# A decoder layer on eight cores: rope tables in quarters, two buffers for the residual load, LN2, gate and LN3 in another order, output stores on GpSimd's queue

## What was changed

The rope tables are computed in four chunks of 1024 instead of two of 2048, and the rotation reads the chunk keys instead of a key that nothing wrote. The residual load has two buffers, in the place where the second gate buffer was, and the gate keeps one buffer. In each tile LN2's steps alternate (main 0, main 1, post 0, main 2, ...), the gate of all four token blocks comes next, and LN3 with the store of all four comes last. The output store is issued by GpSimd instead of SyncE.

```diff
-    HT = 2048
+    HT = 1024
...
-    for h in range(2):
+    for h in range(4):
...
-                     reads=[("ps", ba), "tabs"], writes=[("t1", st_)])
+                     reads=[("ps", ba)] + [("tab", "C", h_) for h_ in range(4)], writes=[("t1", st_)])
...
-    xr = [sb("xr0", [128, D], F32, 198 * KB)]
+    xr = [sb("xr0", [128, D], F32, 198 * KB), sb("xr1", [128, D], F32, 217 * KB)]
...
-    gtmp = [sb("gtmp%d" % i, [128, D], F32, 213 * KB + 4 * KB * i) for i in range(2)]
+    gtmp = [sb("gtmp0", [128, D], F32, 213 * KB)]
...
-            P.op("sp", lambda e, i=i: e.dma_start(out=xr[0][:], in_=x_d[128 * i:128 * (i + 1), :]),
-                 writes=[("xr", 0)], dma=True, lane=("xr", 0))
+            xj = i % 2
+            P.op("sp", lambda e, i=i, xj=xj: e.dma_start(out=xr[xj][:], in_=x_d[128 * i:128 * (i + 1), :]),
+                 writes=[("xr", xj)], dma=True, lane=("xr", xj))
...
-        def gate_tt(tt, Tt=Tt, sg=sg, sp_=sp_, x1=x1, par=par):
+        def gate_a(tt, Tt=Tt, sg=sg, sp_=sp_, x1=x1, par=par):
             i = 4 * Tt + tt
-            st_ = tt % 2
-            bg_, bp_ = 4 * st_, 4 * st_ + 2
+            st_ = 0
+            bg_, bp_ = 4 * (tt % 2), 4 * (tt % 2) + 2
...
+
+        def gate_b(tt, Tt=Tt, x1=x1, par=par):
+            i = 4 * Tt + tt
             ln_norm(x1, par, tt)
             ln_affine(x1, par, tt, "ln3_g", "ln3_b")
-            o = P.op("sp", lambda e, i=i, tt=tt: e.dma_start(out=out_d[128 * i:128 * (i + 1), :], in_=x1[:, tt, :]),
+            o = P.op("pool", lambda e, i=i, tt=tt: e.dma_start(out=out_d[128 * i:128 * (i + 1), :], in_=x1[:, tt, :]),
                      reads=[("x1", par, tt)], writes=[("out", i)], dma=True, lane=("o", par, tt))
             P.final_waits.append(o.idx)
 
-        for tt in range(4):
-            ln2_main(tt)
+        ln2_main(0)
+        ln2_main(1)
         ln2_post(0)
+        ln2_main(2)
         ln2_post(1)
-        gate_tt(0)
+        ln2_main(3)
         ln2_post(2)
         ln2_post(3)
-        gate_tt(1)
-        gate_tt(2)
-        gate_tt(3)
+        for tt in range(4):
+            gate_a(tt)
+        for tt in range(4):
+            gate_b(tt)
```

More of the change, by code:

```diff
@@ L255, in build @@
     e0 = 146 * KB
-    HT = 2048
+    HT = 1024
     pos_i = sb("pos_i", [128, HT], I32, e0)
[L258 to L263, removed]
+    pos_f = sb("pos_f", [128, HT], F32, e0 + 4 * KB)
+    ang = sb("ang", [128, HT], F32, e0 + 8 * KB)
+    a2 = sb("a2", [128, HT], F32, e0 + 12 * KB)
+    ki = sb("ki", [128, HT], I32, e0 + 16 * KB)
+    rr = sb("rr", [128, HT], F32, e0 + 20 * KB)
+    tt_ = sb("tt_", [128, HT], F32, e0 + 24 * KB)
     C1 = 6.28125
     C2 = TWO_PI - C1
-    for h in range(2):
+    for h in range(4):
         cs = slice(h * HT, (h + 1) * HT)
@@ L297, in build @@
                 P.op("act", lambda e, tab=tab, cs=cs: e.activation(out=tab[:, cs], in_=rr[:], func=AF.Sin, scale=ropec[:, 1:2]),
-                     reads=["rr", "ropec"], writes=[("tab", id(tab), h)])
+                     reads=["rr", "ropec"], writes=[("tab", "S", h)])
             else:
                 P.op("act", lambda e, tab=tab, cs=cs: e.activation(out=tab[:, cs], in_=rr[:], func=AF.Sin),
-                     reads=["rr"], writes=[("tab", id(tab), h)])
+                     reads=["rr"], writes=[("tab", "C", h)])
     P.fence()
@@ L382, in build @@
                 P.op("dve", lambda e, st_=st_, ba=ba, cs=cs: e.tensor_tensor(out=t1[st_][:], in0=ps[:, ba, :], in1=TC[:, cs], op=ALU.mult),
-                     reads=[("ps", ba), "tabs"], writes=[("t1", st_)])
+                     reads=[("ps", ba)] + [("tab", "C", h_) for h_ in range(4)], writes=[("t1", st_)])
                 P.op("dve", lambda e, st_=st_, bb=bb, cs=cs: e.tensor_tensor(out=t2[st_][:], in0=ps[:, bb, :], in1=TS[:, cs], op=ALU.mult),
-                     reads=[("ps", bb), "tabs"], writes=[("t2", st_)])
+                     reads=[("ps", bb)] + [("tab", "S", h_) for h_ in range(4)], writes=[("t2", st_)])
                 P.op("pool", lambda e, st_=st_, dest=dest, cs=cs: e.tensor_tensor(out=dest[:, cs], in0=t1[st_][:], in1=t2[st_][:], op=ALU.add),
@@ L735, in stB_main @@
                          reads=[("CT", i, k), ("ring", so[k])], writes=[("ps", b0 + hf)])
-            P.op("dve", lambda e, tt=tt, b0=b0: e.scalar_tensor_tensor(
-                out=x1[:, tt, :].rearrange("p (a b) -> p a b", a=2), in0=xr[0][:].rearrange("p (a b) -> p a b", a=2), scalar=ALPHA,
+            P.op("dve", lambda e, tt=tt, b0=b0, xj=xj: e.scalar_tensor_tensor(
+                out=x1[:, tt, :].rearrange("p (a b) -> p a b", a=2), in0=xr[xj][:].rearrange("p (a b) -> p a b", a=2), scalar=ALPHA,
                 in1=ps[:, b0:b0 + 2, :], op0=ALU.mult, op1=ALU.add),
-                reads=[("xr", 0), ("ps", b0), ("ps", b0 + 1)], writes=[("x1", par, tt)])
+                reads=[("xr", xj), ("ps", b0), ("ps", b0 + 1)], writes=[("x1", par, tt)])
             ln_norm(x1, par, tt)
```

## What the kernel has to compute

```python
def reference(x, p, positions, w_in, ...):          # x (8, 4096, 1024) f32
    h = x @ w_in                                    # [q | k | v | u | z]
    q = _partial_rope(q, positions); k = _partial_rope(k, positions)
    attn = _dilated_attention(q, k, v)              # (window, dilation) = (128,1), (512,4), (2048,16)
    gm = _chunked_gmlp(gelu(u), gelu(z), ln_z_g, ln_z_b, w_s, b_s)
    x = LN1(ALPHA * x + concat(attn, gm) @ w_o)
    a = _causal_dwconv(x @ w_ff_a, conv_w, conv_b)  # width 3
    x = LN2(ALPHA * x + (gelu(a) * (x @ w_ff_b)) @ w_ff_down)     # 2816 wide
    x = LN3(ALPHA * x + sigmoid(x @ w_ple_gate + b_ple_gate) * (p @ w_ple_in))
    return x
```

## The kernel as it stood

| | before |
|---|---|
| time, median of 2 runs | 3761.98 us (3748.9 to 3775.06) |
| the profiled execution: its own time | 3636.14 us |
| the profiled execution: span of the slowest core | 3634.6 us |
| TensorE matmul busy | 2471.9 us (68%) |
| VectorE busy | 1258.0 us (35%) |
| ScalarE busy | 1166.8 us (32%) |
| GpSimd busy | 1023.1 us (28%) |
| mean granted TensorE clock, by core | 0.765 to 0.775 of full speed |

### One profiled run, no edit

How to read it: one execution, slowest core, us unless ns; L and a number is a source line. 1 busy time by engine, 2 the same in 40 slices (tenths; PEclk the granted TensorE clock), 3 DMA queues, 4 the chain that set the end, 5 groups by cost and what they waited for, 6 DMA issues and landing times.

```text
span 3634.6 us, 43308 instructions; the slowest of 8 cores (3611.9 to 3634.6 us)
## 1 busy us (share of the span) xinstructions
PE 2471.9 (68%) x13680; PEld 1268.0 (35%) x13680; DVE 1258.0 (35%) x2093; ACT 1166.8 (32%) x1806; POOL 1023.1 (28%) x1059
## 2 busy tenths in 40 slices
PE   0387885877877856649649468387486496494693
PEld 0235634635635622214323233133233133242331
DVE  7122121122222212225344443453453453444434
ACT  1103303303403445524233332342342342333323
POOL 0142232233242234440330330421411402403304
PEclk9985585586586567869869789688788698697796
DMA  1634034015023020044235144143242342341440
GB/s 32 92 34 37 7 31 40 1 18 59 1 24 53 1 38 1 1 137 137 61 122 138 45 142 134 52 138 103 80 135 78 101 128 69 119 139 47 136 122 23
DMA packets 192877, 259.69 MB, mean 71 GB/s; under 512 B 85520, under 2 KB 92304, under 8 KB 191760
## 3 DMA queue, kind: packets, MB, share of 16 engines
q1 hardware_dynamic: 109968, 216.97, 19.6%
q0 software_dynamic: 82688, 39.96, 10.1%
HBM read 280.03 MB, written 38.80 MB: 88 GB/s over the span
## 4 chain that ended last, share of the span: by engine, by line
PE 42%; DVE 18%; ACT 15%; issue 10%; POOL 7%; DMA 6%; SPq 1%; DVEq 1%; ACTq 0%; POOLq 0%
PE ps L802 8%; PE ps L774 8%; PE ps L350 8%; PE ps L505 5%; PE ps L477 5%; POOL PT L495 4%; DVE lnst L558 4%; PE ps L827 3%; ACT L561 2%; DVE cacc L787 2%; DVE cacc L790 2%; ACT PT L481 2%; ACT cacc L784 2%; DVE x L845 2%; DMA xs<-x 2%
## 5 line engine op out<-in xcount | busy, mean ns | idle before, releaser
L774 PE MATMUL ps<-CC,ring 128*128 128x512 bf16 x2816 | 636.7, 384 | 5.6 <-DVE gT L795 2.4
L693 POOL TENSOR_TENSOR x<-x,lnp_ln_g 128x1024 f32<-128x1024 f32 x96 | 225.4, 2348 | 901.4 <-PE ps L702 560.6
L774 PEld LDWEIGHTS ps<-CC,ring 128*128 128x128 bf16 x2816 | 270.6, 99 | 368.9 <-issue 74.0
L505 PE MATMUL ps<-PT,VB 128*128 128x32 bf16 (+1 forms) x2520 | 294.5, 296 | 146.9 <-POOL PT L495 115.4
L350 PE MATMUL ps<-XT,wbuf 128*128 128x512 bf16 x1280 | 306.2, 405 | 71.8 <-DMA wbuf<-w_in 71.8
L802 PE MATMUL ps<-ring,gT 128*128 128x512 bf16 x1408 | 323.1, 392 | 35.8 <-DVE gT L795 21.7
L481 ACT ACTIVATE PT<-ps 128x512 bf16<-128x512 f32 x344 | 202.2, 593 | 401.9 <-PE ps L477 401.2
L732 PE MATMUL ps<-ring,CC 128*128 128x512 bf16 x512 | 154.7, 463 | 250.7 <-DMA ring<-tape 225.4
L495 POOL TENSOR_TENSOR PT<-PT,mL 128x512 bf16<-128x512 bf16 x148 | 171.7, 1160 | 450.4 <-ACT PT L481 444.0
L477 PE MATMUL ps<-Qt,Kt 64*128 64x32 bf16 (+1 forms) x2520 | 269.4, 264 | 0.0
L505 PEld LDWEIGHTS ps<-PT,VB 128*128 128x128 bf16 x2520 | 194.7, 136 | 212.9 <-issue 207.9
(11 more groups left out here) (102 smaller groups left out, 2938.4 us busy)
## 6 DMA issues: line engine op xcount, KB each, us to landing
ring<-tape SPq DMA_DIRECT2D x672, 256.0 KB, 2.7
xr<-x SPq DMA_DIRECT2D x32, 512.0 KB, 3.9
out<-x SPq DMA_DIRECT2D x32, 512.0 KB, 2.6
xs<-x POOLq DMA_DIRECT2D x32, 256.0 KB, 3.8
tape<-w_ff_a POOLq DMA_DIRECT2D x22, 256.0 KB, 23.8
tape<-w_ff_b POOLq DMA_DIRECT2D x22, 256.0 KB, 23.9
tape<-w_ff_down POOLq DMA_DIRECT2D x22, 256.0 KB, 26.7
wbuf<-w_in POOLq DMA_DIRECT2D x12, 256.0 KB, 4.9
```

The costliest lines, as they stand in the source:

```text
L505: P.op("pe", lambda e, accb=accb, acols=acols, vbt=vbt, hh=hh, pt=pt, pos=pos, N=N, first=first, last=last: e.matmul(ps[:, accb, acols], l ...
L693: P.op("pool", lambda e: e.tensor_tensor(out=x1[:, tt, :], in0=x1[:, tt, :], in1=lnp[gname][:], op=ALU.mult), reads=[("x1", par, tt), ("ln ...
L774: P.op("pe", lambda e, bank=bank, slot=slot, kc=kc, tok0=tok0: e.matmul(ps[:, bank, :], lhsT=ring[slot][:, 128 * kc:128 * (kc + 1)], rhs=C ...
```

## Timing with the edit

Run time went down by 5.7%.

| | before | after |
|---|---|---|
| time, median | 3705.2 us (10 runs) | 3435.98 us (11 runs, 3433.03 to 3439.67) |
| ratio after to before | | 0.9432, 95% interval 0.9413 to 0.9451 |
| the profiled execution: its own time | 3636.14 us | 3435.39 us |
| the profiled execution: span of the slowest core | 3634.6 us | 3433.5 us |
| mean turn (W_a start to W_a start), slowest core | 254.9 us | 226.6 us |

The kernel before takes about 3435.98 / 0.9432 = 3643 us by that ratio.

The account below looks back on a forecast made before the run. The prediction took the turn between 512-token tiles as the bound, with stores in SyncE's queue delaying W_o weights. It subtracted 182 us for seven turns and 5 for the tail: 3762 - 187 = 3575 us, range 3490 to 3650.

Parts of the forecast that it names:

- The stores block the weights: At the tile turn, stores in SyncE's in-order queue delay W_o weights; TensorE's 30.11 us wait (225.4 us over the run) nearly goes.
- Not all of it is gained, since the chain passes to VectorE and then GpSimd: At the turn, only part of TensorE's W_o wait is gained, about 26 us per turn, as VectorE then GpSimd take over.
- GpSimd's row of 47 us: From LN3's first affine near 2321 us, passes 37.6, stores 2.2, p loads 2.2, last load and transposes 5; W_a near 2368.
- About 26 us for each of 7 turns, 182 us: W_a begins near 2368 instead of 2394.74 us, about 26 us for each of 7 turns, 182 us.
- The tail, perhaps 5 us: At the last tile's tail, a further gain of perhaps 5 us.
- The double x buffer adds nothing: The double-buffered x load lies inside the VectorE and GpSimd chain at the turn and adds nothing.
- The rope change is worth zero: In the rope tables, twice the instructions halve only the last 2.0 us sine and pay some overhead: zero.
- The level, 3575 us in a range of 3490 to 3650: Whole kernel: 3762 - 187 = 3575 us, range 3490 to 3650; faster by over 2% given 0.90.
- The other side, stores that hold GpSimd for 11 us each and make the kernel slower: Each store holds GpSimd some 11 us, adding 42 us in each of 8 tiles: about 3910 us; slower given 0.03.

## Review

### Why the prediction was right, and where it was off

**The main cause.** The kernel took 0.9432 of its time because the turn between two 512-token tiles (W_a to W_a) fell from 254.9 to 226.6 us, seven times. Two links in a row made the old turn. First, the output stores stood in SyncE's in-order queue waiting for GpSimd's last LN3 pass, with the next tile's W_o weights and x loads behind them: 17.7 us passed between the last LN3 step on VectorE and the next tile's first residual add, and none with the stores on GpSimd. Second, the gate and LN3 of each block in turn held VectorE for 79.1 us from the first LN2 add to the last LN3 step; all gates in one row and all LN3s in another take 61.0 us. Moving the stores alone to GpSimd gave 17.5 us per turn (ratio 0.9646), the new order with the stores left on SyncE gave 10.1 us (0.9753), and both together 28.3 us. Neither the queue alone nor the order alone is the cause. Within the order's 18 us, up to 7.7 us are ScalarE's table loads (3 instead of 9 per tile, 1.28 us each), which the forecast did not name; no run takes them apart from the rest.

**The stores block the weights: right.** The forecast was that TensorE's wait for weights at W_o, 30.11 us in the turn that it looked at, would nearly go. Over the loop that wait fell from 225.4 to 21.9 us, and 21.7 of what is left is one wait in the first tile.

**Not all of it is gained, since the chain passes to VectorE and then GpSimd: right.** In one turn, counted from the first LN2 add, the next tile's first residual add came 34.2 us earlier, and W_a only 26.3 us earlier; GpSimd's row of LN3 and LN1 passes and stores took back the difference. That this row sets the start of W_a was shown by moving the p loads to its front, with no work taken away: W_a began some 13 us earlier and the kernel took 3378.47 us instead of 3435.98.

**GpSimd's row of 47 us: right within 2 us, in part by luck.** The forecast put the first LN3 pass near 2321 us on the time scale of the old trace, W_a 47 us behind it at 2368, by adding up sixteen passes, four stores, the p loads and some 5 us for the last load and its transposes. Carried over to that scale by the first LN2 add, the pass came at 2320.15 and W_a at 2368.4, 48.3 us behind. The 2321 was an estimate by the place of a neighbouring pass, with no working, so its hit is luck as far as the forecast shows. Inside the row errors cancel. A store was put at 0.55 us and takes 0.60 us plus 0.58 us ahead of it, in which GpSimd stands (in 17 of the 32 stores the trace names its own last pass as what it waits for), so four stores cost 4.7 us instead of 2.2; the sixteen passes take 38.7 us instead of 37.6; but what follows the p loads takes 2.8 us (2311.94 to 2314.70) instead of 5.

**About 26 us for each of 7 turns, 182 us: right mechanism, mis-sized term.** The seven turns gave 198.4 us, 28.3 each. The forecast sized all of them by one turn of the old trace, 252.8 us long from W_a to W_a; the seven run from 252.8 to 256.9 us, with a mean of 254.9. It had taken the shortest. In that very turn the gain was 26.9 us (252.8 against 225.9).

**The tail, perhaps 5 us: right in size.** What comes behind the last W_a became 6.2 us shorter (217.5 to 211.3 us), as the difference of two effects that the forecast did not separate: with the new order and the stores left on SyncE it takes 204.2 us, so the order gains 13.3 us there and the stores on GpSimd give back 7.1.

**The double x buffer adds nothing: right.** With one buffer for the residual load of x put back the kernel took 0.9437 of the old time against 0.9432, and the turn stayed at 226.6 us, although the second add then waited 2.16 us for its load.

**The rope change is worth zero: wrong in size, as far as the traces show.** The forecast set some overhead against half of the last sine (1.0 us) and called it zero. But the rope tables in quarters end at 86.67 us instead of 79.23. Cutting an fp32 tensor-tensor pass of 2048 columns in two adds 2 x 1225 - 2293 = 157 ns, and VectorE runs 38 more instructions, some 6.0 us, against 0.85 us less for the last sine (1.91 to 1.06 us); the other 2.3 us of the 7.4 were not traced. With the tables alone put back to halves the mean span over the cores fell from 3425.4 to 3420.2 us, but the interval of that kernel's ratio (0.9403 to 0.9501) is too wide to show it in the time. The Trainium skill, on the page "VectorE: DVE Perf Modes" (section on the TRN2 errata), gives (N+151)/0.96 ns for an fp32 tensor-tensor add of N columns, found there at 512 and 2048. By the Trainium skill's formula 1024 columns come to an estimate of 1224 ns, and the trace agrees with its 1225.

**The new order as one piece: a cost inside it went unseen.** The forecast did not price the alternation of LN2's steps. With LN2 of all four blocks put back ahead of the copies into CC, the rest unchanged, the kernel took 3418.76 and 3420.3 us instead of 3435.98: the alternation puts copies between the four LN2s on VectorE, and since all gates now stand behind all four blocks, the first gate comes 2.5 us later. Nor was the gate's single buffer priced; no run tests it alone.

**The level, 3575 us in a range of 3490 to 3650: off, though the ratio was not.** The measured 3435.98 us lie 54 us below that range. The forecast subtracted 187 us from 3762 us, a ratio of 0.950 (0.928 to 0.970 for the range), and 0.9432 lies inside. The kernel before takes about 3643 us in the runs that the ratio of 0.9432 compares, which makes the gain 207 us; of the 139 us between 3575 and 3436, 119 are that base and 20 the size.

**The other side, stores that hold GpSimd for 11 us each and make the kernel slower: did not come.** The issue takes 0.60 us. It is the time to hand the store over, not to move its 512 KB: the store lands 3.4 us after its issue (median of 32). The Trainium skill says on the page "Perfetto Trace Analysis" (section "Summary: the profiler window per engine type") that the profiled window of a DMA issued by GpSimd ends with its descriptors and leaves out the movement of the data, with which the trace agrees.

### What to carry to other kernels

A DMA issue that waits for its data held every load behind it in the same in-order queue here, so look for idle time whose releaser is a load and then at what stood ahead of that load; try the stores of late results in a queue that no urgent load stands in, such as that of the engine that makes them. "Perfetto Trace Analysis" of the Trainium skill says (section "DMA Optimizations") that it may make sense to give inputs to one engine and outputs to another. Moving the stores away from the loads of weights and x was worth a ratio of 0.9646 by itself, and running the gates in one row and the LN3s in another took a further 10.8 us off each turn. Before you multiply a gain by the number of turns, take the mean turn; take the base from the runs that you will compare with; and when a wait falls, follow the chain to the next in-order engine and see what small issue waits at its end, as the p loads did here.

### What the runs showed of the hardware that was not expected

A store issued by GpSimd behind its own pass costs more than its 0.60 us: in all four stores of the turn shown, GpSimd stood 0.56 to 0.58 us ahead of the issue. With the stores on SyncE the same eight LN3 passes took 19.2 us (2297.56 to 2316.75), with them on GpSimd 23.0 us to the end of the last pass (2266.42 to 2289.41). It is a small price against the 17.5 us per turn that the freed queue gives, but it lies on the row that now closes the turn, and behind the last W_a, where there is no next tile to gain for, the stores on GpSimd cost 7.1 us.
